# The squares of the chunk outputs move from GpSimd to ScalarE in a hybrid decoder step

**Trace summary.** How to read it: one execution, slowest core, us unless ns; L and a number is a source line. 1 busy time by engine, 2 the same in 40 slices (tenths; PEclk the granted TensorE clock), 3 DMA queues, 4 the chain that set the end, 5 groups by cost and what they waited for, 6 DMA issues and landing times.

```text
span 1476.7 us, 28091 instructions
## 1 busy us (share of the span) xinstructions
PE 1373.7 (93%) x10686; PEld 1251.9 (85%) x10686; DVE 809.4 (55%) x2972; ACT 514.4 (35%) x781; POOL 198.5 (13%) x288
## 2 busy tenths in 40 slices
PE   6998979899999789789898999999999999999998
PEld 6998956578988788668676787898999999999998
DVE  4687749868899689854244322234544443432222
ACT  4323356537834323222123332123332222222211
POOL 1000012213310735102210000000111111100000
PEclk9999999999999999869898999999999999999999
DMA  8569755554541323487799999932233332323231
GB/s 308 150 240 307 261 177 188 166 172 132 169 101 44 115 65 109 152 251 233 256 338 336 345 341 317 301 130 72 87 92 95 89 98 87 100 83 93 79 93 69
DMA packets 254507, 252.58 MB, mean 171 GB/s; under 512 B 22465, under 2 KB 215115, under 8 KB 254341
## 3 DMA queue, kind: packets, MB, share of 16 engines
q1 hardware_dynamic: 254373, 250.79, 53.4%
HBM read 235.66 MB, written 15.29 MB: 170 GB/s over the span
## 4 chain that ended last, share of the span: by engine, by line
PE 74%; DVE 9%; issue 6%; ACT 3%; DMA 3%; POOL 2%; SPq 1%; POOLq 0%; ACTq 0%; DVEq 0%
PE ps L1074 58%; PE ps L1103 4%; DVE wring L2223 2%; DVE kring L2223 1%; POOL R L2787 1%; PE ps L1423 1%; PE ps L1115 1%; DMA kring<-in_cache_v 1%; DMA vring<-in_cache_v 1%; PE ps L1538 1%; PE ps L1409 1%; SPq L748 1%; PE ps L1390 1%; DVE wring_split L612 1%; DVE R L2223 1%
## 5 line engine op out<-in xcount | busy, mean ns | idle before, releaser
L1074 PE MATMUL ps<-obT_split,wring_split 128*128 128x268 f32 (+2 forms) x1296 | 264.2, 285 | 0.0
L1074 PE MATMUL ps<-obT_split,qv_split 128*128 128x260 f32 (+2 forms) x1040 | 219.3, 292 | 4.1 <-DVE wring_split L612 2.1
L1074 PEld LDWEIGHTS ps<-obT_split,wring_split 128*128 128x128 f32 (+1 forms) x1296 | 201.4, 189 | 0.5
L1074 PE MATMUL ps<-obT_split,vring_split 128*128 128x260 f32 (+1 forms) x960 | 196.7, 286 | 0.8 <-issue 0.8
L612 DVE TENSOR_TENSOR wring_split<-wring,vring_split 128x1024 fp32r<-128x1024 f32 (+1 forms) x92 | 118.0, 1283 | 143.6 <-ACT vring_split L606 143.6
L1074 PE MATMUL ps<-xn_split,vring_split 128*128 128x260 f32 (+1 forms) x960 | 193.3, 282 | 0.0
L1074 PEld LDWEIGHTS ps<-obT_split,qv_split 128*128 128x128 f32 (+1 forms) x1040 | 162.1, 190 | 29.9 <-issue 26.6
L1074 PE MATMUL ps<-xn_split,qv_split 128*128 128x260 f32 (+2 forms) x912 | 186.2, 286 | 0.0
L612 DVE TENSOR_TENSOR wring_split<-wring,qv_split 128x1024 fp32r<-128x1024 f32 (+1 forms) x73 | 91.2, 1250 | 152.6 <-ACT qv_split L606 152.5
L1074 PEld LDWEIGHTS ps<-obT_split,vring_split 128*128 128x128 f32 x960 | 147.9, 188 | 3.0 <-issue 2.6
L1074 PEld LDWEIGHTS ps<-xn_split,vring_split 128*128 128x128 f32 x960 | 148.0, 188 | 0.1
(11 more groups left out here) (402 smaller groups left out, 2203.8 us busy)
## 6 DMA issues: line engine op xcount, KB each, us to landing
wring<-in_w_in SPq DMA_DIRECT2D x72, 512.0 KB, 5.7
kring<-in_cache_k SPq DMA_DIRECT2D x64, 512.0 KB, 4.9
vring<-in_cache_v SPq DMA_DIRECT2D x64, 512.0 KB, 5.9
kring<-in_cache_v SPq DMA_DIRECT2D x64, 512.0 KB, 5.6
wring<-in_w_ffn_in SPq DMA_DIRECT2D x44, 512.0 KB, 3.8
vring<-in_cache_k SPq DMA_DIRECT2D x24, 512.0 KB, 5.1
R<-in_cache_k SPq DMA_DIRECT2D x24, 512.0 KB, 6.9
wring<-in_cache_k SPq DMA_DIRECT2D x16, 512.0 KB, 3.7
```

The costliest lines, as they stand in the source:

```text
L1074: last = mm(ps[0:m, 2 * (t % 2) + i, 0:n], fr(w), fr(x[k][:, a + i * n:a + i * n + n]), start=(k == 0 and w is w_h and x is hi), stop=(k = ...
```

**Starting point.**

| what | us |
|---|---|
| median of three runs | 1479.33 |
| lowest and highest run | 1477.61, 1481.99 |
| the profiled execution | 1478.41 |
| span of the profiled execution | 1476.7 |
| TensorE matmul busy | 1373.7 (93% of the span) |
| VectorE busy | 809.4 (55%) |
| ScalarE busy | 514.4 (35%) |
| GpSimd busy | 198.5 (13%) |

**Reference program.**

```python
def gdn_chunk(S, xs):
    q, k, v, g, beta = xs
    ...
    v_new = u - jnp.einsum('bhck,bhkv->bhcv', w, S)
    qk = jnp.einsum('bhid,bhjd->bhij', q, k) * decay
    o = jnp.einsum('bhck,bhkv->bhcv', q * jnp.exp(G)[..., None], S) + jnp.einsum('bhij,bhjv->bhiv', qk, v_new)
    ...
    return S_new, o

def gdn_finish(o, z, norm_w):
    o = jnp.transpose(o, (0, 2, 1, 3))
    o = o * lax.rsqrt(jnp.mean(o * o, axis=-1, keepdims=True) + EPS) * norm_w.astype(F32)
    ...
```

**Modification.** GpSimd no longer squares O. ScalarE does, with one Square activation over the whole of O, placed in its list after the exponentials of the next chunk's decay columns and ahead of the logarithm of the norm. The square waits for the second half of O and, as before, for the sums of the chunk before it (which read the same buffer). The count that VectorE waits for before the sum is now ScalarE's.

```diff
-            act_keys += [(c, "rl"), (c, "rt")] + (both(c, "ot") if not more else [])
+            act_keys += [(c, "sq"), (c, "rl"), (c, "rt")] + (both(c, "ot") if not more else [])
...
-            pool_keys += level(c + 2, "L", 32) + level(c + 2, "L", 64) + [(c, "sq")]
+            pool_keys += level(c + 2, "L", 32) + level(c + 2, "L", 64)
...
                     if c + 1 < TT:
                         decay_columns(c + 1)
+                    if c:
+                        after("dve", c - 1, "ss")
+                    else:
+                        after("pool", 1, ("L", 64), 1)
+                    after("dve", c, "o", 1)
+                    go(osq[0:n, :, :], O[0:n, :, :], ACT.Square).then_inc(g_act, 1)
                     after("dve", c, "ms")
...
-                    after("pool", c, "sq")
+                    after("act", c, "sq")
                     v.tensor_reduce(onr[0:n, 0:H], osq[0:n, :, :], AX.X, ALU.add).then_inc(g_dve, 1)
...
                 level_mask(c + 2, 64)
-                after("dve", c, "o", 0)
-                after("dve", c, "o", 1)
-                if c:
-                    after("dve", c - 1, "ss")
-                else:
-                    after("pool", 1, ("L", 64), 1)
-                g_.tensor_tensor(osq[0:n, :, :], O[0:n, :, :], O[0:n, :, :], ALU.mult).then_inc(g_pool, 1)
                 if c + 1 < TT:
                     decay_columns(c + 1)
```

**Forecast.** The prediction took the chunk stage to be bound mostly by VectorE, in the third chunk by TensorE. Stalls and the last wait sum to 5.8 us, less half a microsecond: 1479.3 - 5.3 = 1474.0 us, within 1471.0 to 1478.5.

**After the run.** The edit saved 0.98% of the run time.

The changed kernel takes 1464.46 us, the median of six runs (1460.82 to 1469.43); the kernel before, run beside it, takes 1478.47 us, also of six (1476.93 to 1482.16). The ratio is 0.9902, with a 95% interval from 0.9876 to 0.9927. That is 14.0 us less, where 5.3 us less were forecast, and it lies outside the forecast range. The profiled execution took 1462.44 us, its span is 1460.7 us against 1476.7 us before.

A forecast was written before the change was run, and what follows sets the result against it.

The forecast's parts named there:

- the shorter wait in the last chunk: Last chunk: VectorE waits for the square itself; 1.89 us on GpSimd become about 1.1 to 1.2 on ScalarE, 0.7 less.
- The stall: First, second, fourth chunk: page instruction beside GpSimd's square takes 1.90 us, neighbour 0.20; removing it gives 1.69, 1.70, 1.69 us.
- The decay masks: Chunk stage: masks following the square on GpSimd only come earlier and stall VectorE as before; no gain counted.
- The third chunk: Third chunk: gains nothing, because TensorE sets its pace (the row at 591.12).
- TensorE's durations were taken as fixed: Chunk stage: the 5.8 us sum held only VectorE's stalls and the last chunk's wait, with no term for TensorE's clock.
- the feared hold-up by a change of function on ScalarE: Last chunk: Square among Exp and Ln holds ScalarE up some 2 us; part of the 1481 us case, slower 0.04.
- The value-page stage: Next stage: should move forward nearly whole, half a microsecond lost; if loads keep their pace, part of the 1481 us case.

The follow-up runs named there:

- The first lot of 24: Kernel before, with idle TensorE products in its waits from the third chunk's end on, 24 and 14 ahead of the transposes of O: 1473.87 us, ratio 0.9963.

**Why the prediction was too small.**

The change moved the squares of the chunk outputs from GpSimd to ScalarE. The kernel became 14.0 us faster (1478.47 to 1464.46 us), where 5.3 us were forecast. The main cause of what was measured is that GpSimd's multiply no longer holds VectorE up. When GpSimd was given the same multiply again, into a buffer that nobody reads and with the squares left on ScalarE, the kernel took 1478.67 us, the time of the kernel before (1478.62 us beside it). Of the 16.0 us between the two profiled executions 8.5 us are that time of VectorE itself, with the shorter wait in the last chunk; 7.1 us are TensorE's clock, which the shorter waits for VectorE kept up.

**The stall was seen rightly.** The prediction said that a VectorE instruction on a key page beside GpSimd's 2.04 us multiply takes 1.90 us in the chain where its neighbours take 0.20 (1.97 and 0.28 in the timeline, where they overlap), and that ScalarE's square would not do this. Beside ScalarE's 1.06 us square the page instructions kept their length, as in the fourth chunk, where those that start beside it took 0.28 us each, except where another GpSimd instruction ran; beside the multiply put back, one took 1.97 us again. The Trainium skill, in "SBUF — State Buffer", section "Who interferes with whom", says that a VectorE instruction with two SBUF inputs contends with a GpSimd instruction that reads SBUF, and that ScalarE waits for nobody. By that rule the page instruction, which multiplies keys by a query in SBUF, stops and the square on ScalarE doesn't; the traces agree, with 1.97 us and 1.06 us. The same section of the Trainium skill says that GpSimd instructions which only write don't contend. The trace of the kernel before agrees at another place (start, us, engine, instruction): beside a memset on GpSimd page instructions keep 0.28 us, while the one beside the product just ahead of it took 0.53.

```profile
409.95 0.50 POOL L2875 TENSOR_TENSOR R<-R,lvl 128x128 f32<-128x128 f32 x1
410.06 0.53 DVE L2223 CUSTOM_DVE_ANT_0 kring<-kring,qv 128x128 f32<-128x128 f32 x1
410.51 0.95 POOL L2935 MEMSET vring<- 128x1024 f32 x1
410.53 0.28 DVE L2223 CUSTOM_DVE_ANT_0 kring<-kring,qv 128x128 f32<-128x128 f32 x1
```

**The decay masks do not stall VectorE as before.** The prediction said that the masks which follow the square on GpSimd only come earlier and cost the same. In each of the first two chunks one of the two masks now runs beside a VectorE instruction that reads PSUM, which kept its length (1.28 us for two), instead of beside a page instruction, which it had stretched from 0.28 to 0.70 us. That is 0.4 us more in each: these chunks gained 2.1 us where 1.7 were forecast.

**The third chunk was read wrongly.** The prediction gave it no gain because the chain of waits runs through TensorE there, up to a product that ends at 598.2 us. It gained 1.73 us (26.15 to 24.42 us), like the others. The chain had followed VectorE's masking of the query products (L2434) back to the TensorE lot that ended last before it, the next chunk's state products (L1409), whose result that instruction doesn't use; its own operand, the lot of L1357, had been ready since about 595.5 us. In the timeline of the kernel before:

```profile
590.40 1.97 DVE L2223 CUSTOM_DVE_ANT_0 wring<-wring 128x128 f32<-128x128 f32 x1
593.57 1.95 PE L1357 MATMUL ps<-R 128*128 128x128 f32 x16
596.23 1.95 PE L1409 MATMUL ps<-qv,R 128*128 128x128 f32 x16
597.60 1.28 DVE L2434 TENSOR_TENSOR R<-ps,R 128x512 f32<-128x512 f32 x2
```

VectorE had no pause there from 587 us to the scaled O at 601.4 us, so VectorE set the pace, with a 1.97 us stall among its instructions. (VectorE's busy shares in the four slices of the chunk stage are 8, 9, 8 and 5 tenths in the page, not 8, 9, 6 and 8 as given with the times before; in the third of these slices it is busier than TensorE, which has 7.)

**The step that failed most is that TensorE's durations were taken as fixed.** The sum held only VectorE's stalls and the shorter wait in the last chunk. But TensorE ran the last chunk's products at a granted clock of 0.50 before, its level of 1.2 GHz, after it had idled 3.29 us at the end of the third chunk, then 1.4, 2.4 and 2.1 us in the fourth. After the change the first of these waits was 1.56 us and the third was gone, the clock in those products was 0.80 in the mean, and they took 11.25 us instead of 16.97. The fourth chunk lost 1.4 us more in the same way: its first products took 3.60 us before and 2.16 after. That this is the clock, and that TensorE's idling lowered it, was shown without the change: the kernel before, with idle products on TensorE fitted into those waits, took 1468.17 us, 10.9 us less, with all the stalls in place, and its last products took 10.3 us. (In the traces 8.4 us of that lie in the chunk stage; the rest is of the size by which what follows the stage differs between all traces here, 822.2 to 827.3 us.) The sign of it stood in the page from the start: in the 17th and 18th of the 40 slices the granted clock is given as 8 and 6 tenths, where nearly all others have 9.

**What each cause is worth.** Stalls and wait count 8.5 us in the traces (2.1, 2.1, 1.7 and 1.7 in four chunks, 0.9 in the last one), where the forecast's terms came to 5.8; the clock counts 7.1 (1.4 and 5.7), for which it had no term. The runs with idle products bear both out. The chunk stage, from the first chunk's masked products to the start of the next stage, took 128.5 us before and 113.4 after the change; with idle products in TensorE's waits it took 120.1 and 112.0. So with the clock held up the change is worth 8.1 us in the stage, and the same idle products give 8.4 us to the kernel before but only 1.4 to the changed one, which had most of that already. By the medians the change is worth 5.9 us with idle products in both (1468.17 to 1462.23 us); that this is near the 5.3 forecast is chance, since the two traces differ by 5.2 us the other way behind the chunk stage. How far the clock falls is also not the same from run to run: after one and the same wait of 2.81 us ahead of the second chunk's transposes, where no idle products stood, these took 1.97 us in five of the seven traces and 1.09 in two. The six runs of the changed kernel spread over 8.6 us, from 1460.82 us at a mean granted clock of 0.966 to 1469.43 us at 0.962, in the order of their clocks.

**The last chunk and the next stage went as forecast.** The square for which VectorE waits there fell from 1.89 to 1.06 us, 0.83 less where 0.7 was said, and the feared hold-up by a change of function on ScalarE did not come: the trace of the changed kernel has no table load on ScalarE (ACT_TABLE_LOAD) between 520 and 630 us. The value-page stage, which might have given the gain back, moved forward whole: the last of its products began at 961.7 us before and at 946.9 after, a lead of 14.8 us, after 13.9 at the start of the stage.

**What to carry to other kernels.**

When an engine that TensorE waits for gets faster, look at the granted clock of the stretch as well as at the waits: shorter pauses gave back nearly as much again here through TensorE's clock, and idle products in the pauses show how much without any other change. An elementwise GpSimd instruction can cost VectorE nearly its own length (here 1.7 us for one of 2.04) if VectorE is then reading two SBUF operands, even if nobody waits for the result; look beside it for an instruction that is far longer than its neighbours. Before a chain is read as "this engine sets the pace", check in the timeline that the instruction it leads to really uses what the chain says released it.

**What was not expected of the hardware.**

TensorE's clock cost the kernel before over 8 us in one stretch of 39 us (21.60 to 20.20 us and 17.0 to 10.3 us with the waits filled), and 40 idle products that compute nothing made the kernel 10.9 us faster. One idle 128x128x128 product in float32 shows as two matmul records and took 0.24 us in the first fitted lot (22 records in 2.62 us). The first lot of 24 took 5.5 us in a wait of 3.29 us; that is why it overran.
